# The sample's v: scale and offset after the z loop, in the free h buffer, with the stores after the unit's weight loads

### What is the reference?

```python
# per layer (DEPTH = 2), for the prompt and for the sample
h = rms_norm(x, norm_g) * (1 + scale) + shift
u, v, z_a, q, f, i, z_b, g_a, g_b = split(h @ w_in)
v   = layer_norm(gelu(v), ln_v_g, ln_v_b)              # (x - mean) * rstd * g + b
y_a = gelu(u) * (tril(W_s) v + b_s) * silu(z_a)        # branch A
o, s_new = hgrn2_recurrence(silu(q), k, i, log_f, s0)  # branch B, 8 heads, 128x128 states
y_b = rms_norm(o) * silu(z_b)
m = sigmoid(g_a) * (y_a @ w_pa) + sigmoid(g_b) * (y_b @ w_pb)
x = x + gate * (m @ w_o)
# outputs: y, s_new of prompt and sample, and for the sample alone the v behind its scale and offset
```

### Which lines change?

In the sample units the f32 copy of v goes to the h buffer of the other unit (`gvs`) in place of rows of `fr`. GpSimd's four operations (scale and offset for two token blocks) stand behind the loop over the dense list. The stores of v and of the state stand behind all 24 weight loads of the unit. ScalarE waits for the stores of v ahead of the squares for the second sample unit, in place of its wait ahead of that unit's v, and VectorE waits for GpSimd's operations ahead of the merge's column 4, which overwrites `bcg`.

```diff
+        gvs = [[hT[i][:, 4 * k:4 * k + 4, :].rearrange("p a b -> p (a b)").bitcast(F32) for k in range(2)] for i in range(2)]
...
 # ScalarE
+                gv = gvt if q["p"] else gvs[(u + 1) % 2]
...
-                        elif not q["p"] and l == 1:
-                            e.wait_ge(d_vo, 32)
-                        e.activation(out=gvt[tb % 2][...], ..., func=AF.Gelu_apprx_tanh)
+                        e.activation(out=gv[tb % 2][...], ..., func=AF.Gelu_apprx_tanh)
...
                     if not split:
+                        e.wait_ge(d_vo, 32)
                         squares(("norm", u + 1), t, u)
...
 # VectorE: bn_stats, the normalised v and its bf16 copy read and write gv in place of gvt
...
                 for dc in range(8):
+                    if not q["p"] and dc == 4:
+                        e.wait_ge(t_vo.sem, t_vo.at(u, 4))
...
 # GpSimd, in the loop over the dense list
-                    if not q["p"] and d in (4, 6):
-                        tb = (d - 4) // 2
-                        e.wait_ge(d_bc, 32 * (l + 1))
-                        e.wait_ge(t_vn.sem, t_vn.at(u, 2 * tb + 2))
-                        e.tensor_tensor(out=gvt[tb], in0=gvt[tb], in1=bcg, op=ALU.mult)
-                        e.tensor_tensor(out=gvt[tb], in0=gvt[tb], in1=bcb, op=ALU.add)
...
 # GpSimd, behind that loop
                 casts(u, 13)
+                if not q["p"]:
+                    gv = gvs[(u + 1) % 2]
+                    e.wait_ge(d_bc, 32 * (l + 1))
+                    for tb in range(NB):
+                        e.tensor_tensor(out=gv[tb], in0=gv[tb], in1=bcg, op=ALU.mult)
+                        e.tensor_tensor(out=gv[tb], in0=gv[tb], in1=bcb, op=ALU.add)
...
 # SyncE, in the loop over the 24 blocks
-                    if not q["p"] and i == 14:      # 2 stores of v, each behind its offset
-                    ...
-                    if not q["p"] and i == 18:      # 4 stores of the state
-                    ...
                     load(2 if i in ADA.get(u, {}) else 1)
+                if not q["p"]:                      # the same 6 stores, behind the loop
+                    ...
```

More of the change, by code:

```diff
@@ L722, in act_prog @@
                             e.wait_ge(t_vn.sem, t_vn.at(u, tb - 1))
-                        elif not q["p"] and l == 1:
-                            e.wait_ge(d_vo, 32)
-                        e.activation(out=gvt[tb % 2][:, half * 512:(half + 1) * 512], in_=pbank[where[("v", u, k)]][:, :], func=AF.Gelu_apprx_tanh)._wait_ge(full, nfull[("v", u, k)]).then_inc(t_gv.sem, 1)
+                        e.activation(out=gv[tb % 2][:, half * 512:(half + 1) * 512], in_=pbank[where[("v", u, k)]][:, :], func=AF.Gelu_apprx_tanh)._wait_ge(full, nfull[("v", u, k)]).then_inc(t_gv.sem, 1)
                     elif kind == "u":
@@ L910, in y_feat @@
                     e.tensor_scalar(out=ybT[:, h, :T], in0=pbank[where[("yT", u, h)]][:, :].bitcast(BF16)[:, :T], scalar1=pv[:, l, 32 + h:33 + h], scalar2=None, op0=ALU.mult)._wait_ge(full, nfull[("yT", u, h)]).then_inc(t_yT.sem, 1)
-                dense = dense_order(NB)
+                dense, gv = dense_order(NB), gvt if q["p"] else gvs[(u + 1) % 2]
                 for i in range(len(dense)):
@@ L918, in dve_prog @@
                         tb, half = (d - 1) // 2, (d - 1) % 2
-                        e.bn_stats(st6[:, tb, half], gvt[tb % 2][:, half * 512:(half + 1) * 512])._wait_ge(t_gv.sem, t_gv.at(u, d)).then_inc(t_bn.sem, 1)
+                        e.bn_stats(st6[:, tb, half], gv[tb % 2][:, half * 512:(half + 1) * 512])._wait_ge(t_gv.sem, t_gv.at(u, d)).then_inc(t_bn.sem, 1)
                         if half:
@@ L925, in dve_prog @@
                         if q["p"]:
-                            e.tensor_scalar(out=vtok[:, tb, :], in0=gvt[tb % 2], scalar1=mv[:, tb, 0:1], scalar2=rsv[:, tb:tb + 1], op0=ALU.subtract, op1=ALU.mult).then_inc(t_vn.sem, 1)
+                            e.tensor_scalar(out=vtok[:, tb, :], in0=gv[tb % 2], scalar1=mv[:, tb, 0:1], scalar2=rsv[:, tb:tb + 1], op0=ALU.subtract, op1=ALU.mult).then_inc(t_vn.sem, 1)
                         else:
-                            e.tensor_scalar(out=gvt[tb % 2], in0=gvt[tb % 2], scalar1=mv[:, tb, 0:1], scalar2=rsv[:, tb:tb + 1], op0=ALU.subtract, op1=ALU.mult).then_inc(t_vn.sem, 1)
-                            e.tensor_copy(out=vtok[:, tb, :], in_=gvt[tb % 2])._wait_ge(t_vn.sem, t_vn.at(u, 2 * tb + 1)).then_inc(t_vn.sem, 1)
+                            e.tensor_scalar(out=gv[tb % 2], in0=gv[tb % 2], scalar1=mv[:, tb, 0:1], scalar2=rsv[:, tb:tb + 1], op0=ALU.subtract, op1=ALU.mult).then_inc(t_vn.sem, 1)
+                            e.tensor_copy(out=vtok[:, tb, :], in_=gv[tb % 2])._wait_ge(t_vn.sem, t_vn.at(u, 2 * tb + 1)).then_inc(t_vn.sem, 1)
                     used_up = {("zb", NB - 1): 6, ("zb", 2 * NB - 1): 7, ("v", 2 * NB - 1): 9, ("u", 7): 11, ("za", 7): 13}.get(dense[i])
@@ L1127, in pool_prog @@
                         e.tensor_tensor(out=rsv[:, tb:tb + 1], in0=rsv[:, tb:tb + 1], in1=mhalf[:, 0:1], op=ALU.pow)._wait_ge(t_lv.sem, t_lv.at(u, 2 * tb + 1)).then_inc(t_lv.sem, 1)
-                    if not q["p"] and d in (4, 6):
-                        tb = (d - 4) // 2
-                        e.wait_ge(d_bc, 32 * (l + 1))
-                        e.wait_ge(t_vn.sem, t_vn.at(u, 2 * tb + 2))
-                        e.tensor_tensor(out=gvt[tb], in0=gvt[tb], in1=bcg, op=ALU.mult).then_inc(t_vo.sem, 1)
-                        e.tensor_tensor(out=gvt[tb], in0=gvt[tb], in1=bcb, op=ALU.add)._wait_ge(t_vo.sem, t_vo.at(u, 2 * tb + 1)).then_inc(t_vo.sem, 1)
                     n = (i - 7) // 2
@@ L1147, in pool_prog @@
                 casts(u, 13)
+                if not q["p"]:
+                    gv = gvs[(u + 1) % 2]
+                    e.wait_ge(d_bc, 32 * (l + 1))
+                    for tb in range(NB):
+                        e.tensor_tensor(out=gv[tb], in0=gv[tb], in1=bcg, op=ALU.mult)._wait_ge(t_vn.sem, t_vn.at(u, 2 * tb + 2)).then_inc(t_vo.sem, 1)
+                        e.tensor_tensor(out=gv[tb], in0=gv[tb], in1=bcb, op=ALU.add)._wait_ge(t_vo.sem, t_vo.at(u, 2 * tb + 1)).then_inc(t_vo.sem, 1)
                 if u + 1 < NU - 1:
@@ L1238, in sp_prog @@
                             e.dma_start(out=xT[nx % 2][:, :, 0:256], in_=xs_d[:, :, :]).then_inc(d_x[nx % 2], 16)
-                    if not q["p"] and i == 14:
-                        for tb in range(2):
-                            e.wait_ge(t_vo.sem, t_vo.at(u, 2 * tb + 2))
-                            e.dma_start(out=v_out[l, tb * 128:(tb + 1) * 128, :], in_=gvt[tb]).then_inc(d_vo, 16)
-                    if not q["p"] and i == 18:
[L1244 to L1248, removed]
                     if q["p"] and q["last"] and i == 18:
@@ L1252, in sp_prog @@
                     load(2 if i in ADA.get(u, {}) else 1)
+                if not q["p"]:
+                    for tb in range(2):
+                        e.wait_ge(t_vo.sem, t_vo.at(u, 2 * tb + 2))
+                        e.dma_start(out=v_out[l, tb * 128:(tb + 1) * 128, :], in_=gvs[(u + 1) % 2][tb]).then_inc(d_vo, 16)
+                    e.wait_ge(t_S.sem, t_S.at(u, 32))
+                    e.dma_start(out=ss_out[l, 0], in_=S[:, l]).then_inc(d_so, 16)
+                    e.dma_start(out=ss_out[l, 1], in_=qx[:, :, 2:4, :].rearrange("p h b x -> p h (b x)").bitcast(F32)[:, :, 0:128]).then_inc(d_so, 16)
+                    e.dma_start(out=ss_out[l, 2], in_=ktl[:, :, 256:512].bitcast(F32)).then_inc(d_so, 16)
+                    e.dma_start(out=ss_out[l, 3], in_=szb[:, 2:4, :].rearrange("p a b -> p (a b)").bitcast(F32).rearrange("p (h v) -> p h v", h=8)).then_inc(d_so, 16)
             for k in range(2):
```

### Where does the old version spend its time?

One profiled execution on the slowest core, in us unless ns is written; L12 is line 12 of the kernel. 1 busy time (PEld: TensorE's weight loads), 2 busy tenths in 40 slices (PEclk: granted clock), 3 DMA queues, 4 the chain that ended last, 5 costly groups with the idle time before them and its releaser, 6 DMA issues.

```text
span 3362.9 us, 57114 instructions; the slowest of 8 cores (3339.1 to 3362.9 us)
## 1 busy us (share of the span) xinstructions
PE 3157.1 (94%) x18462; PEld 1573.8 (47%) x18462; DVE 2062.3 (61%) x3886; ACT 1629.9 (48%) x3986; POOL 1459.2 (43%) x1658
## 2 busy tenths in 40 slices
PE   5789998899999999999999999999999999999787
PEld 2334544445454544445444545444444445444555
DVE  4736657376584748476675657484846566574555
ACT  4414446164453627364554546373635364654462
POOL 3434425346352535445362525353543535252423
PEclk9999999999999999999999999999999999999888
DMA  8898768976787667766564545455455444465876
GB/s 158 205 192 169 162 140 168 184 178 173 164 223 191 183 174 181 176 194 207 179 191 168 152 157 151 157 190 168 163 188 170 145 166 153 150 190 201 263 250 201
DMA packets 173455, 603.24 MB, mean 179 GB/s; under 512 B 92144, under 2 KB 102768, under 8 KB 108016
## 3 DMA queue, kind: packets, MB, share of 16 engines
q1 hardware_dynamic: 154160, 459.07, 41.0%
q0 software_dynamic: 19008, 140.52, 24.6%
HBM read 637.28 MB, written 78.64 MB: 213 GB/s over the span
## 4 chain that ended last, share of the span: by engine, by line
PE 55%; DVE 13%; ACT 9%; DMA 8%; POOL 7%; issue 7%; SPq 1%; POOLq 0%; DVEq 0%; ACTq 0%
PE pb L387 44%; PE pb L394 8%; DMA sb_wb<-wall 6%; POOL sb_xa L1017 2%; DVE sb_st L919 2%; ACT sb_h L624 1%; DVE sb_S L902 1%; POOL sb_kd L1073 1%; DVE sb_x L811 1%; DVE sb_vtok L926 1%; DMA sb_wb<-wsc 1%; DVE sb_fr L842 1%; ACT sb_ktl L677 1%; ACT sb_fr L670 1%; POOL sb_fr L1092 1%
## 5 line engine op out<-in xcount | busy, mean ns | idle before, releaser
L387 PE MATMUL pb<-sb_h,sb_wb 128*128 128x512 bf16 (+1 forms) x6912 | 1516.0, 371 | 83.2 <-DMA sb_wb<-wall 36.3
L387 PEld LDWEIGHTS pb<-sb_h,sb_wb 128*128 128x128 bf16 x6912 | 669.9, 99 | 807.2 <-issue 138.1
L394 PE MATMUL pb<-sb_wb,sb_h 128*128 128x512 bf16 x3264 | 768.7, 386 | 44.4 <-DMA sb_wb<-wall 29.5
L976 DVE SCALAR_TENSOR_TENSOR sb_fr<-sb_fr,pb 128x512 f32<-128x512 f32 (+1 forms) x288 | 189.6, 658 | 631.7 <-PE pb L387 631.7
L394 PEld LDWEIGHTS pb<-sb_wb,sb_h 128*128 128x128 bf16 x3264 | 316.3, 99 | 412.1 <-issue 74.0
L750 ACT ACTIVATE sb_fr<-pb 128x512 f32<-128x512 f32 (+1 forms) x288 | 164.5, 574 | 698.1 <-PE pb L387 562.5
L1092 POOL TENSOR_TENSOR sb_fr<-sb_fr 128x512 f32<-128x512 f32 (+1 forms) x144 | 174.6, 1212 | 534.7 <-DVE sb_fr L845 534.7
L387 PE MATMUL pb<-sb_gu,sb_wb 128*128 128x512 bf16 (+1 forms) x1152 | 260.7, 370 | 4.0 <-DVE sb_gu L967 4.0
L387 PE MATMUL pb<-sb_kdT,sb_wb 128*128 128x512 bf16 (+1 forms) x1152 | 259.5, 368 | 0.0
L1146 POOL TENSOR_TENSOR sb_fr<-sb_fr,sb_gu 128x512 f32<-128x512 f32 (+1 forms) x144 | 160.8, 1117 | 194.3 <-ACT sb_fr L731 194.2
L387 PE MATMUL pb<-sb_vtok,sb_wb 128*128 128x512 bf16 (+1 forms) x1152 | 240.8, 367 | 2.0 <-DVE sb_vtok L978 0.6
(11 more groups left out here) (147 smaller groups left out, 4543.0 us busy)
## 6 DMA issues: line engine op xcount, KB each, us to landing
sb_wb<-wsc SPq DMA_DIRECT2D x314, 1024.0 KB, 6.1
sb_wb<-wall POOLq DMA_DIRECT2D x126, 1024.0 KB, 12.8
wsc<-sb_wb SPq DMA_DIRECT2D x48, 1024.0 KB, 8.2
yp<-sb_x SPq DMA_DIRECT2D x8, 2048.0 KB, 7.5
sb_x<-xp SPq DMA_DIRECT2D x7, 2048.0 KB, 13.0
sb_Bsp<-bspd SPq DMA_DIRECT2D x17, 512.0 KB, 7.9
sb_x<-xp POOLq DMA_DIRECT2D x1, 2048.0 KB, 12.6
sb_x<-spw POOLq DMA_DIRECT2D x1, 2048.0 KB, 21.6
```

The lines of the kernel that those rows point to most:

```text
L387: ins = e.matmul(p_[:, :T], lhsT=w_[:, kc, j * 128:(j + 1) * 128], rhs=src[:, kc, :T], start=kc == 0, stop=kc == 7)
L394: ins = e.matmul(p_[:, :], lhsT=h_[:, kc, tb * 128:(tb + 1) * 128], rhs=w_[:, kc, :], start=kc == 0, stop=kc == 7)
L976: e.scalar_tensor_tensor(out=gate[k % 4][:, :T], in0=gate[k % 4][:, :T], scalar=1.0, in1=pbank[where[("pm", u, k)]][:, :T], op0=ALU.add, o ...
```

### How fast was the old version?

| what | us |
|---|---|
| time before, median of 3 | 3363.87 (3363.59 to 3820.86) |
| profiled execution, its own time | 3364.41 |
| its span on the slowest core (core 1) | 3362.9 |
| spans of the 8 cores | 3339.1 to 3362.9 |
| TensorE matmul busy | 3157.1 (94%) |
| VectorE busy | 2062.3 (61%) |
| ScalarE busy | 1629.9 (48%) |
| GpSimd busy | 1459.2 (43%) |

### What was predicted before the run?

In the two sample units TensorE was taken as bound by a chain of dependences: banks, branch A's products, merge weights. Gains of about 17 us less 3 us lost gave 14 us net and 3350 us, range 3341 to 3360 us.

### Faster or slower?

Run time stayed within half a per cent, down by 0.43%.

| what | before | after |
|---|---|---|
| median of 20 runs each, us | 3376.64 | 3357.94 |
| median of those runs that the ratio uses (16 and 18), us | 3372.9 | 3356.8 |
| lowest run, us | 3362.45 | 3348.85 |
| profiled execution, its own time, us | 3364.41 | 3354.05 |
| its span on the slowest core, us | 3362.9 (core 1) | 3352.4 (core 2) |

The ratio of the times is 0.9957, with a 95% interval of 0.9941 to 0.9973: 0.43% faster, 14 us of 3364.

The account below looks back on a forecast made before the run.

Parts of the forecast that it names:

- Bank waits, 8 to 9 us: Sample units: with GpSimd's scale and offset out of the normaliser's chain, 8 to 9 of 11.9 us of bank waits go.
- Transposes of y_B freed from the stores of v, 3 to 4 us before the merge: SyncE's queue: transposes no longer behind v's stores give back about half of 4.0 and 3.2 us, 3 to 4 us.
- GpSimd's operations beside the merge, put at nothing because GpSimd has little to do there: Merge of the sample units: the four moved GpSimd operations run beside it, with no cost allowed for them.
- Weight waits in the merge, 5 us: Merge: state stores no longer hold the queue ahead of block 18, taking 5 of 6.8 us of weight waits.
- A loss of 3 us at the hand-over, from the stores' traffic and ScalarE's wait for v's stores: Start of the second sample unit: stores meet its first weights, ScalarE waits before the norm; 3 us lost, once.
- The net, 14 us: Whole kernel: gains of about 17 us in the sample units, less 3 us lost to stores and ScalarE's wait.
- The strongest way to the other side: Second sample unit's start: six stores hold SyncE's queue and DMAs, expose some 12 us; time about 3372 us; no chance given.
- The time, 3350 us: Whole kernel: 3350 us, range 3341 to 3360 us, with chance 0.97 of staying within 2%.

### Why the net came out as forecast, and the level and one term did not

The main cause of the gain is twofold, and both parts were forecast. GpSimd's scale and offset of v left the chain that makes the normaliser of branch B, and the stores of v and of the state left SyncE's queue ahead of the merge's weights. With the operations alone put back into the list, TensorE's waits for branch B's banks were 11.1 us again and the two sample units took 5.4 us more. With the state stores alone put back ahead of block 18, the merges took 2.2 and 1.3 us longer and the two units 5.2 us more (means of four cores). The share of the stores of v is argued and not shown: before the change SyncE's queue stood 13.2 us in the first sample unit for the offset ahead of them, but no run puts them back alone.

Two steps of the forecast failed. It put the cost of GpSimd's operations beside the merge at nothing, and they took back 4.6 us; and it took the level from which the gain was subtracted from three runs. Point by point:

- *Bank waits, 8 to 9 us:* right. The stretch from the first statistics of v up to the last gated head (VectorE's last product with branch B's normaliser, which frees a bank) shrank by 4.6 us in each unit, 9.2 in all. The waits fell from 11.3 to 3.6 us (means of eight cores), matmuls at a higher granted clock took 2.3 us less, and waits for weights came to 0.9.
- *Transposes of y_B freed from the stores of v, 3 to 4 us before the merge:* about right, but hidden. VectorE's scaling of y_B, which follows the transposes, began 7.1 and 7.3 us behind the last head, not 8.7 and 8.2. With GpSimd's operations back in the list, so that they meet nothing here, the stretch from the last gated head to the first merged column took 28.8 us in both units, 4.0 less than before.
- *GpSimd's operations beside the merge, put at nothing because GpSimd has little to do there:* this is the term that failed. In the changed kernel that same stretch took 33.4 us, against 32.8 before the change and 28.8 with the operations in the list: by this comparison the operations cost 4.6 us, and took back all that the transposes gained. They begin one product too early: VectorE's last product of branch A took 2.05 us and not 0.42 beside the first of them, in both units, and the merge waits for it. With GpSimd held back until that product was done, the stretch up to the product's end was 2.0 and 2.1 us shorter and the two units took 4.8 us less.
- *Weight waits in the merge, 5 us:* right in kind, low in size. On the mean of the cores the waits fell by 4.5 us, from 5.1 to 0.6; the merges shrank by 6.9 us in all, since TensorE's matmuls in them took 2.4 us less, at a granted clock of 0.994 and not 0.947 of full speed.
- *A loss of 3 us at the hand-over, from the stores' traffic and ScalarE's wait for v's stores:* right in size, 2.9 us. The wait accounts for it; it stands ahead of the squares though only the writes to h behind them need it. With the wait moved behind the norm's root, the hand-over took 54.8 us, against 57.9 with the change and 55.0 without. The traffic is there, with TensorE's waits for weights in this stretch up from 0.5 to 1.8 us, but no run shows a cost of its own.
- *The net, 14 us:* the eight cores' means give 12.8 us, the times a ratio of 0.9957, which is 14 us. That it fits is in part luck: a cost of 4.6 us that was left out is nearly made up by the other gains, which came out 3 us above the forecast together. The strongest way to the other side, some 12 us lost to the stores at the hand-over, did not come about.
- *The time, 3350 us:* the level failed too. It was the median of before's three runs (3363.59, 3363.87 and 3820.86 us), less 14. Twenty runs put before at 3376.64 us and the changed kernel at 3357.94, 8 us above the forecast though within its range. Set against the three-run median, 5.9 us of gain are left; set against as many runs of before, it is 14 us by the ratio, and 16 between the medians of the runs that the ratio uses. A sign of this spread stood in the profile: the cores' spans differed by 24 us in one execution, nearly all of it ahead of the sample units (these took 255.9 to 263.2 us). Why the slowest core's time swings so from run to run stays open.

On VectorE's slow product, the Trainium skill, "SBUF — State Buffer", section "Who interferes with whom", says that a VectorE instruction with two inputs in SBUF contends with a GpSimd instruction that reads SBUF, that the port pair they share is an exclusive lock, and that the order of issue decides which of the two waits. The trace agrees: the product reads two SBUF tiles, started 0.79 us behind GpSimd's operation and ended 0.28 us behind its end, while VectorE's operations that take one input from PSUM (0.42 us each in the merge) kept their time beside GpSimd.

### What carries over to other kernels?

Work moved off a critical chain lands beside something else: look at which instruction will run next to it, and hold it back by one step if that one is on the path. A wait that protects a buffer belongs just ahead of the first write to that buffer; when a store is moved to a later place, a wait on it that cost nothing before can become dear. Where the slowest of eight cores swings by more than the effect, measure the stretch that changed, on every core.

### What did the hardware show that was not expected?

- A GpSimd operation can hold up VectorE until it ends: the same product took 0.42 us alone and 2.05 us beside a GpSimd operation of 2.56 us, and with GpSimd held back by one product a sum in the merge took 2.55 us in its place.
- Issuing a store of 512 KB held SyncE's queue 0.66 us for the first and 5.47 us for the third of the four stores of the state, which follow one another behind the two stores of v; the fourth took 4.42 us.
- In this case a wait cost TensorE more than its own length: behind a wait of 4.36 us for weights the granted clock was 0.51 for some 7 us, and eight matmuls took 1.91 us in place of 1.04.
